# Mixture of experts in a decoder layer: 64-slot blocks for the tokens over 128, a table for gathers two blocks ahead, padding skipped, large tiles aligned

## The chip, the core and the metric

The kernel is one program on one core of a Trainium2 chip. What counts is the time of one execution on the device in microseconds (us). The core's engines run side by side and wait for one another through semaphores: TensorE (PE in the profile; PEld is its loading of stationary operands), VectorE (DVE), ScalarE (ACT), GpSimd (POOL) and SyncE (SP). SP and POOL issue the transfers; SP's go over hardware queues, POOL's indirect ones, which follow a list of row numbers, over a software queue (q0).

## The reference

One decoder layer over 2048 tokens of width 1024, in float32: a norm, one input projection, two groups of attention heads, an output projection, a mixture of 32 experts of hidden width 512 (two of them for each token) and a last norm.

```python
def rms_norm(x, g):
    y = xf * lax.rsqrt(jnp.mean(xf * xf, axis=-1, keepdims=True) + EPS)
    return y * g
...
def hier_moe(xn, w_rg, b_rg, w_re, b_re, w_gate, w_up, w_down):
    pg = jax.nn.softmax(xt @ w_rg + b_rg, axis=-1)
    p_top, g_idx = lax.top_k(pg, 1)                        # 1 of 4 groups
    el_sel = (xt @ w_re + b_re) of the chosen group        # 8 experts
    v2, i2 = lax.top_k(el_sel, TOP_K_IN_GROUP)             # 2 of them
    gates = jax.nn.softmax(v2, axis=-1) * p_top
    ...
    def run_block(args):
        xb, e = args
        h = jax.nn.silu(xb @ w_gate[e]) * (xb @ w_up[e])
        return h @ w_down[e]
    ...
    out = zeros.at[slot_tok].add(ys * slot_gate[:, None])
...
def reference(x, ...):
    n1 = rms_norm(x, norm1_g)
    qkv = n1 @ w_in                                        # 1024 -> 2304
    o_diff = diff_attention(rope(dq), rope(dk), dv, lam, subln_g)
    o_swa = swa_sink_attention(rope(sq), rope(sk), sv, sinks)
    x = x + concatenate([o_diff, o_swa]) @ w_out
    x = x + hier_moe(rms_norm(x, norm2_g), ...)
    return rms_norm(x, final_g)
```

## The kernel before

The program has four stages, one after the other. The input projection multiplies 16 tiles of 128 tokens by `w_in`. Attention follows, then the output projection with the router (`output_projection`), then the experts (`experts`). To come near float32's accuracy with the rounded type `F32R`, each large product is split: a rounded high part and a low part, the rest. `split_product` runs three matmuls, high by low, low by high and high by high (L60 to L62).

In `output_projection`, `choose` finds each token's two experts, `place` computes for each of the 4096 assignments the row of the slot table in DRAM (`slots_d`) to which its token's number, gate and a flag go, and `scatter` writes them there. The flag says that this expert is the later one of the token's two. `block_table` turns the count of each expert into `starts` and `ends`, the first and the last block of 128 slots.

In `experts`, `over_experts` walks over the 32 experts on every engine: first the blocks before an expert's last one, in a loop of run-time length, then the last one with `replaced` set. Beside that last block the weights of the next expert are split in place, in twelve pieces: ScalarE rounds a raw piece to its high part (`highs`, L1840) as soon as TensorE has used the old one, VectorE subtracts to get the low part (`lows`, L1879), and SP then loads the next raw pair (1 MB, `raw_pieces`).

A block goes like this. POOL copies a column of the slot table to `fetch` and gathers 128 rows of the normed input to `x` (`gather`, for the block after). TensorE transposes `x` (`turn_x(b + 1)`, L1943, in the middle of block b), ScalarE and VectorE split it into `xT_hi` and `xT_lo`. TensorE runs the gate product to `g_ps` (24 matmuls of 512 columns), the up product to `u_ps` (48 of 256 columns), the transposes of the hidden rows (`turn_h`, L1951, four) and the down product to `y_ps` (24 of 512). ScalarE takes Silu of the gate (`hid`, L1847) and scales `y` by the gate value in `own` (L1856). POOL adds `y` to the rows of `acc_scratch` in DRAM (`add`, L1729, an accumulating transfer). Padding slots point to rows behind the 2048 real ones.

The last norm is done along the way. When an expert is the later one of a token's two, that token's row is final once its block has been added. So for each block POOL waits for the landing of `add` (`move_on`), sets `own` anew, and fetches those rows (`fetch_whole`, to `whole`); ScalarE sums their squares in the next block (`square`, L1821), POOL makes `rstd` of it (`scale`, L1743 and L1746), VectorE scales them (`normalize`, L1897) and POOL writes them to the output (`store`, L1755). Each engine runs its list in order: what stands behind a waiting instruction waits too. On ScalarE `square` stands ahead of Silu, between `highs(0)` and `highs(1, 2)`.

## Time and profile before

| what | value |
|---|---|
| median of 3 runs | 2106.96 us (2100.74 to 2109.05) |
| the profiled execution | 2109.44 us, its span 2107.5 us |
| TensorE busy | 1989.9 us (94%) |
| VectorE, ScalarE, GpSimd busy | 1323.2, 1157.9, 833.3 us |
| DMA | 420.62 MB, mean 200 GB/s |

The span is the time from the first to the last instruction. Busy time of TensorE is a sum of overlapping matmuls, whose ends are modelled; how far apart they start is the better measure of their cost. In a row of groups there stand the count, the busy time, the mean duration in ns, and the idle time of the engine ahead of them with what ended it. In a row of the timeline there stand the start, the duration, the engine, the line, the operation, what is written and read, and the count. In a row of sums by stretch there stand the length, the busy time (and count) of PE, PEld, DVE, ACT and POOL, the granted share of TensorE's clock (1.00 is 2.4 GHz, 0.50 is 1.2 GHz), the DMA engines' share and GB/s.

### The profile page before, as it was taken

To read this page: it belongs to the slowest core of one execution; us is meant where nothing else is said; L and a number is where in the kernel's file an instruction comes from. 1 tells how busy PE (TensorE), PEld (TensorE's weight loads), DVE (VectorE), ACT (ScalarE), POOL (GpSimd) and SP (SyncE) were. 2 spreads that over 40 slices of the span, in tenths; PEclk is the share of its full clock that TensorE was granted. 3 is DMA by queue.
4 is the path that set the end of the run, shared out by engine and by line. 5 is a ranking of instruction groups with operands and counts; after the bars stand their busy time and mean duration, and the time that the engine had idled before them with its cause. 6 is when DMAs were issued, how large, how long until landed. Compare 5 with 4: busy or idle time off the path is not lost. (4 is left out here: it accounts for less than half of the span.)

```text
span 2107.5 us, 39825 instructions
## 1 busy us (share of the span) xinstructions
PE 1989.9 (94%) x12627; PEld 1696.8 (81%) x12628; DVE 1323.2 (63%) x2411; ACT 1157.9 (55%) x2421; POOL 833.3 (40%) x1024
## 2 busy tenths in 40 slices
PE   7999999979999999989999688999999999999997
PEld 5888888857777787868778577888888888888886
DVE  5333333338888888845565568777776667795763
ACT  4211111128888889853333267666666657674662
POOL 2322222213656644431332344444444434443443
PEclk9999999989999999999999899999999999999999
DMA  7433333365363543224544579988889988997863
GB/s 224 148 117 120 118 120 121 112 182 151 106 171 99 132 107 91 69 70 161 183 137 150 199 269 367 327 283 299 301 287 313 327 266 295 345 373 241 303 209 87
DMA packets 230708, 420.62 MB, mean 200 GB/s; under 512 B 27290, under 2 KB 165146, under 8 KB 206529
## 3 DMA queue, kind: packets, MB, share of 16 engines
q1 hardware_dynamic: 201312, 351.34, 48.8%
q0 software_dynamic: 29296, 68.03, 12.7%
q8 instruction: 54, 0.88, 0.2%
q14 instruction: 46, 0.37, 0.1%
HBM read 344.35 MB, written 110.41 MB: 216 GB/s over the span
## 5 line engine op out<-in xcount | busy, mean ns | idle before, releaser
L742 ACT ACTIVATE prob<-score,nmax 128x512 f32<-128x512 f32 (+3 forms) x464 | 263.8, 578 | 25.8 <-DVE nmax L892 25.4
L60 PE MATMUL proj<-w_in_lo,n1T_hi 128*128 128x512 f32 (+1 forms) x640 | 243.9, 381 | 3.4 <-DVE w_in_lo L245 3.3
L62 PE MATMUL proj<-w_in_hi,n1T_hi 128*128 128x512 f32 (+1 forms) x640 | 238.8, 373 | 0.0
L892 DVE TENSOR_REDUCE nmax<-score 128x2 f32<-128x1024 f32 (+3 forms) x232 | 212.5, 920 | 41.8 <-PE score L940 40.3
L61 PE MATMUL proj<-w_in_hi,n1T_lo 128*128 128x512 f32 (+1 forms) x640 | 238.7, 373 | 0.0
L60 PE MATMUL u_ps<-wu_lo,xT_hi 128*128 128x256 f32 x752 | 216.9, 288 | 0.0
L61 PE MATMUL u_ps<-wu_hi,xT_lo 128*128 128x256 f32 x752 | 213.4, 284 | 0.0
L62 PE MATMUL u_ps<-wu_hi,xT_hi 128*128 128x256 f32 x752 | 213.4, 284 | 0.0
L1879 DVE TENSOR_TENSOR wg_lo<-raw_pieces,wg_hi 128x1024 fp32r<-128x1024 f32 x124 | 148.0, 1221 | 92.3 <-ACT wg_hi L1840 92.3
L807 POOL TENSOR_SCALAR prob<-prob,scale,lam 128x512 f32<-128x512 f32 (+3 forms) x168 | 136.8, 826 | 154.4 <-DVE scale L879 144.8
L264 DVE TENSOR_TENSOR cosx<-proj,rope_sb 128x512 f32<-128x512 f32 (+1 forms) x64 | 37.8, 591 | 213.3 <-PE proj L62 209.5
L60 PE MATMUL y_ps<-wd_lo,hT_hi 128*128 128x512 f32 x376 | 155.5, 414 | 0.0
L1879 DVE TENSOR_TENSOR wd_lo<-raw_pieces,wd_hi 128x1024 fp32r<-128x1024 f32 x128 | 148.0, 1219 | 10.7 <-ACT wd_hi L1863 10.7
L759 ACT COPY aT<-aT_ps 128x512 f32<-128x512 f32 (+3 forms) x232 | 122.2, 527 | 53.0 <-PE aT_ps L957 51.1
L957 PE MATMUL aT_ps<-ident,prob 128*128 128x128 f32 x792 | 131.0, 281 | 18.5 <-DVE prob L898 14.5
L62 PE MATMUL y_ps<-wd_hi,hT_hi 128*128 128x512 f32 x376 | 147.4, 392 | 0.0
L61 PE MATMUL y_ps<-wd_hi,hT_lo 128*128 128x512 f32 x376 | 147.0, 391 | 0.0
L60 PE MATMUL g_ps<-wg_lo,xT_hi 128*128 128x512 f32 x376 | 146.5, 390 | 0.1
L61 PE MATMUL g_ps<-wg_hi,xT_lo 128*128 128x512 f32 x376 | 146.4, 389 | 0.0
L62 PE MATMUL g_ps<-wg_hi,xT_hi 128*128 128x512 f32 x376 | 146.4, 389 | 0.0
L61 PEld LDWEIGHTS u_ps<-wu_hi,xT_lo 128*128 128x128 f32 x752 | 144.7, 192 | 1.8
L60 PEld LDWEIGHTS u_ps<-wu_lo,xT_hi 128*128 128x128 f32 x752 | 144.4, 192 | 1.8
(261 smaller groups left out, 5176.8 us busy)
## 6 DMA issues: line engine op xcount, KB each, us to landing
raw_pieces<-in_w_down SPq DMA_DIRECT2D x64, 1024.0 KB, 10.6
raw_pieces<-in_w_gate SPq DMA_DIRECT2D x62, 1024.0 KB, 8.2
raw_pieces<-in_w_up SPq DMA_DIRECT2D x62, 1024.0 KB, 7.7
qk_scratch<-qkT SPq DMA_DIRECT2D x94, 256.0 KB, 2.6
xT_sb<-in_xT SPq DMA_DIRECT2D x16, 512.0 KB, 5.0
h<-in_x SPq DMA_DIRECT2D x16, 512.0 KB, 6.5
acc_scratch<-h SPq DMA_DIRECT2D x16, 512.0 KB, 3.1
n_scratch<-n SPq DMA_DIRECT2D x16, 512.0 KB, 5.6
```

Source lines behind the costliest of these rows:

```text
L60: pe.matmul(out, hi, w_lo, start=first, stop=False)
L61: pe.matmul(out, lo, w_hi, start=False, stop=False)
L62: return pe.matmul(out, hi, w_hi, start=False, stop=last)
L264: dve.tensor_tensor(cosx[:, slot, 0:heads, :], src, cos.to_broadcast([P, heads, HD]), ALU.mult)
L742: act.activation(prob[:, n % RING, c, 0:w], score[:, n % BUFS, c, 0:w], ACT.Exp, bias=nmax[:, c, n:n + 1], accum_out=part[:, c, n:n + 1]). ...
L759: act.copy(aT[:, u % TURNED, 0:w], aT_ps[:, 0:w]).then_inc(aT_ready, 1)
L807: ins = pool.tensor_scalar(slot[:, 1, :], slot[:, 1, :], scale[:, 1, u:u + 1], lam[:, 5:6], ALU.mult, ALU.mult)
L892: dve.tensor_reduce(nmax[:, :, n:n + 1], score[:, n % BUFS, :, 0:w], AX.X, ALU.max, negate=True).then_inc(max_ready, 1)
L957: mm = pe.transpose(aT_ps[:, n * P:(n + 1) * P], prob[:, u % RING, c, b * P:(b + 1) * P], ident[:, :])
L1879: dve.tensor_tensor(piece(LO, k), raw_piece(raw, k), piece(HI, k), ALU.subtract)\
```

## The change

An expert's first 128 tokens go into one full block, the others into blocks of 64 slots. In `over_experts` the small blocks (`small_block`) run first, the full one (`full_block`) last; the full one takes over the splitting of the next weights. `starts` now counts small blocks alone, and `block_table` also makes `order`, a table on the chip of the slot-table row of every block in the order of running.

In a small block the 64 tokens stand twice in the 128 rows. The low part of one copy and the high part of the other lie side by side as one stationary operand of 128 columns, and `packed_product` runs two matmuls, against the low and the high weights. The two halves of the result are rows that have to be added: for gate and up, ScalarE copies the raw products to SBUF and `fold_parts` multiplies them by `fold` (two identities below one another, 64 columns), which transposes and adds; for `y`, ScalarE scales one half and VectorE scales and adds the other (`y_part`).

POOL reads a block's row from `order` and gathers for the block after the next (`gather_ahead`), behind `add`, and in a full block behind `store`. All indirect transfers skip rows over 2047, and `x` is cleared once. `square` stands behind Silu, and `normalize` behind the first half of `hidden`. The slot table has 31 rows an expert in place of 16. Tiles of three dimensions with 512 elements or more begin at multiples of 512 bytes, and the small ones are moved behind them; the buffer of raw weights keeps its place.

```diff
+def boundary(shape):
+
+    return 512 if len(shape) > 2 and math.prod(shape[1:]) >= 512 else 32
...
+HP = P // 2
+SLOT_BLOCKS = 1 + (SEQ - P) // HP
...
+                    dve.tensor_scalar(block_step[:, :], rank_block[:, :], 1.0, float(E - HP * LISTED), ALU.max, ALU.mult)\
+                        .then_inc(place_step, 1)
+                    dve.wait_ge(place_step, base + 9)
+                    dve.tensor_tensor(dest[:, t, :], block_step[:, :], place_to[:, :], ALU.add).then_inc(place_step, 1)
...
-                    dve.tensor_scalar(nb[0:E, :], nb_i[0:E, :], 1.0, None, ALU.max).then_inc(place_step, 1)
+                    dve.tensor_scalar(nb[0:E, :], nb_i[0:E, :].to_broadcast([E, P]), -2.0, 0.0, ALU.add, ALU.max)\
...
+                    dve.tensor_copy(starts[0:1, :], start_ps[0:1, :])
+                    dve.tensor_tensor(block_at[:, :], start_ps[:, 0:E], consts[:, 1, :], ALU.add).then_inc(place_step, 1)
...
+                    dve.wait_ge(counted, TILES + 3)
+                    dve.tensor_copy(order[0:1, :], row_ps)
...
+        xT = sb("xT", [P, KD, 2 * P], F32R)
+        xT_hi, xT_lo = xT[:, :, 0:P], xT[:, :, P:]
...
+        fold = sb("fold6", [P, HP])
...
-                        one_block(b, e, False, e * SLOT_BLOCKS + b - first, e * SLOT_BLOCKS + b + 1 - first)
-                one_block(last, e, replaced, e * SLOT_BLOCKS + last - first, (e + 1) * SLOT_BLOCKS if replaced else 0)
+                    with eng.Fori(first, last) as n:
+                        small_block(n + e, e, n, last - n)
+                full_block(last + e, e, replaced)
...
+                def gather(b):
+                    row = pool.value_load(order[0:1, b:b + 1] if static(b) else order[0:1, bass.ds(b, 1)],
+                                          min_val=0, max_val=LISTED - 1)
+                    pool.tensor_copy(fetch[:, :], slots[:, bass.ds(within(row), 1), 0].bitcast(I32)).then_inc(fetch_ready, 1)
...
                     pool.indirect_dma_start(x[:, :], None, n2_d,
-                                            bass.IndirectOffsetOnAxis(ap=fetch[:, :], axis=0)).then_inc(x_in, 16)
+                                            bass.IndirectOffsetOnAxis(ap=fetch[:, :], axis=0),
+                                            bounds_check=SEQ - 1, oob_is_err=False).then_inc(x_in, 16)
...
+                                            y[:, :], None, bounds_check=SEQ - 1, oob_is_err=False,
+                                            compute_op=ALU.add).then_inc(own_free, 16)
...
+                    pool.wait_ge(x_in, b * 16 + 32)
                     pool.sem_inc(passed, 1)
-                    gather(b + 1, within(after))
+                    gather(b + 2)
+
+                def small_block(b, e, n, left):
                     add(b)
-                    scale(b)
+                    normal_root(b)
+                    aim_store(b)
+                    gather_ahead(b)
+                    move_on(b)
+                    pool.tensor_copy(own[:, :].bitcast(I32), slots[:, bass.ds(within(left * N_EXPERTS + e), 1), :].bitcast(I32))\
+                        .then_inc(own_ready, 1)
+                    pool.wait_ge(own_ready, b * OWN_STEPS + (OWN_STEPS + 1))
+                    pool.sem_inc(passed, 1)
+                    pool.tensor_copy(own[0:HP, 0:3:2].bitcast(I32), pads[0:HP, 0:3:2].bitcast(I32)).then_inc(own_ready, 1)
+                    pool.wait_ge(own_ready, (b + 2) * OWN_STEPS)
+                    pool.sem_inc(passed, 1)
                     store(b)
+                    fetch_whole(b)
+
+                def full_block(b, e, replaced):
+                    add(b)
+                    normal_root(b)
+                    aim_store(b)
+                    store(b)
+                    if replaced:
+                        gather_ahead(b)
                     move_on(b)
-                    pool.tensor_copy(own[:, :].bitcast(I32), slots[:, bass.ds(within(here), 1), :].bitcast(I32))\
-                        .then_inc(own_ready, 1)
+                    pool.tensor_copy(own[:, :].bitcast(I32), slots[:, bass.ds(within(e), 1), :].bitcast(I32))\
+                        .then_inc(own_ready, OWN_STEPS)
                     fetch_whole(b)
...
+                pool.dma_start(slot[:, 0:3 * N_EXPERTS], listed[:, 0:3 * N_EXPERTS]).then_inc(slots_in, 16)
+                for half in range(2):
+                    pool.dma_start(slot[half * HP:(half + 1) * HP, SMALL], listed[HP:, SMALL]).then_inc(slots_in, 16)
+                for padding in (own, pads):
...
+                pool.memset(x[:, :], 0.0).then_inc(x_cleared, 1)
                 pool.memset(y[:, :], 0.0).then_inc(y_ready, 1)
+                pool.tensor_tensor(fold[:, :], ident[:, 0:HP], ident[:, HP:], ALU.add).then_inc(fold_ready, 1)
                 pool.wait_ge(own_free, 32)
-                gather(0, 0)
+                pool.wait_ge(slots_in, 48)
+                pool.wait_ge(x_cleared, 1)
+                gather(0)
...
+                pool.wait_ge(x_in, 16)
+                pool.sem_inc(passed, 1)
+                gather(1)
...
+                def small_block(b, e, n, left):
+                    act.wait_ge(g_done, b + 1)
+                    act.wait_ge(h_turned, b * 2 + 1)
+                    act.copy(hid[:, :], g_ps[:, :]).then_inc(part_out, 1)
+                    act.wait_ge(y_ready, b + 1)
+                    act.wait_ge(u_done, b * 2 + 1)
+                    act.copy(u_part[:, 0:HALF], u_ps[:, 0, 0:HALF]).then_inc(part_out, 1)
+                    square(b)
+                    act.wait_ge(h_turned, b * 2 + 2)
+                    act.activation(act_g[:, :, :], fold_ps[:, 0:KF, :], ACT.Silu).then_inc(silu_ready, 1)
+                    act.wait_ge(u_done, b * 2 + 2)
+                    act.copy(u_part[:, HALF:], u_ps[:, 1, 0:HALF]).then_inc(part_out, 1)
...
+                    act.wait_ge(own_ready, (b + 2) * OWN_STEPS)
+                    act.activation(y_part[HP:P, :], y_ps[0:HP, :, :].rearrange("p a b -> p (a b)"), ACT.Copy,
+                                   scale=own[0:HP, 1:2]).then_inc(y_scaled, 1)
...
-                    highs(0)
-                    square(b)
-                    highs(1, 2)
+                    highs(0, 1, 2)
                     act.wait_ge(g_done, b + 1)
                     act.wait_ge(h_turned, b * 2 + 1)
                     act.activation(hid[:, :], g_ps[:, :], ACT.Silu).then_inc(silu_ready, 1)
+                    square(b)
                     highs(3, 4, 5)
...
+                def small_hidden(b, half):
+                    ks = slice(2 * half, 2 * half + 2)
+                    up = fold_ps[:, KF:, :] if half == 0 else late_ps
+                    dve.wait_ge(silu_ready, b + 1)
+                    dve.wait_ge(h_turned, b * 2 + (half + 2))
+                    dve.tensor_tensor(act_h[:, ks, :], act_g[:, ks, :], up, ALU.mult).then_inc(hid_ready, 1)
+                    dve.wait_ge(hid_ready, b * 2 + (half + 1))
+                    dve.tensor_copy(hT[:, ks, 0:HP], act_h[:, ks, :]).then_inc(hT_ready, 1)
+                    dve.wait_ge(hT_ready, b * 2 + (half + 1))
+                    dve.tensor_tensor(hT[:, ks, HP:P], act_h[:, ks, :], hT[:, ks, 0:HP], ALU.subtract).then_inc(hT_split, 1)
...
+                def small_block(b, e, n, left):
+                    small_hidden(b, 0)
+                    small_hidden(b, 1)
+                    split_xT(b + 1)
+                    normalize(b)
+                    dve.wait_ge(y_done, b + 1)
+                    dve.wait_ge(y_scaled, n + 1)
+                    dve.scalar_tensor_tensor(out=y[HP:P, :], in0=y_ps[HP:P, :, :].rearrange("p a b -> p (a b)"),
+                                             scalar=own[HP:P, 1:2], in1=y_part[HP:P, :],
+                                             op0=ALU.mult, op1=ALU.add).then_inc(y_ready, 1)
+
...
                     lows(0, 1, 2)
-                    normalize(b)
                     dve.wait_ge(silu_ready, b + 1)
                     hidden(b, 0)
-                    lows(3)
+                    normalize(b)
                     split_hT(b, 0)
                     hidden(b, 1)
-                    lows(4, 5)
+                    lows(3, 4, 5)
                     split_hT(b, 1)
                     split_xT(b + 1)
                     lows(6, 7, 8, 9, 10, 11)
...
+                def packed_product(out, packed, w_hi, w_lo, first, last):
+
+                    pe.matmul(out, packed, w_lo, start=first, stop=False)
+                    return pe.matmul(out, packed, w_hi, start=False, stop=last)
+
+                def fold_parts(out, raw, ks):
+                    for i, k in enumerate(ks):
+                        mm = pe.matmul(out[:, i, :], raw[:, k * P:(k + 1) * P], fold[:, :], start=True, stop=True)
+                    return mm
...
+                            if (half, k) == (1, 3):
+                                pe.wait_ge(part_out, n * 3 + 2)
+                                fold_parts(fold_ps[:, 0:KF, :], hid, range(KF))
+                                fold_parts(fold_ps[:, KF:, :], u_part, range(2)).then_inc(h_turned, 1)
+                    turn_x(b + 1)
+                    pe.wait_ge(part_out, n * 3 + 3)
+                    fold_parts(late_ps, u_part, range(2, KF)).then_inc(h_turned, 1)
+                    pe.wait_ge(y_ready, b + 1)
+                    for k in range(KF):
...
+                        for half in range(2):
+                            cols = slice(half * 512, (half + 1) * 512)
+                            mm = packed_product(y_ps[:, half, :], hT[:, k, 0:P], wd[0][:, k, cols], wd[1][:, k, cols],
+                                                k == 0, k == KF - 1)
+                    mm.then_inc(y_done, 1)
...
+                pe.wait_ge(fold_ready, 1)
                 spin(pe, y_ps[:, 0, 0:P], ident[:, :], 40)
```

TensorE in a block that is not the last of its expert, half way through the up product, before (`ident` is the identity, `hid` the hidden rows):

```order
L61 MATMUL u_ps<-wu_hi,xT_lo 128x256
L62 MATMUL u_ps<-wu_hi,xT_hi 128x256
L1947 ISA
L1951 MATMUL g_ps<-ident,hid 128x128 x2
L60 MATMUL u_ps<-wu_lo,xT_hi 128x256
L61 MATMUL u_ps<-wu_hi,xT_lo 128x256
L62 MATMUL u_ps<-wu_hi,xT_hi 128x256
```

The same place after (`fold` is the pair of identities, `y_part` holds the up product's copies):

```order
L2076 MATMUL u_ps<-wu_lo,xT 128x256
L2077 MATMUL u_ps<-wu_hi,xT 128x256
L2101 ISA
L2081 MATMUL fold_ps<-fold,hid 128x64 x4
L2081 MATMUL fold_ps<-fold,y_part 128x64 x2
L2095 REGISTER_ALU
L2076 MATMUL u_ps<-wu_lo,xT 128x256
L2077 MATMUL u_ps<-wu_hi,xT 128x256
```

Two products stand for three, and six folds for two transposes; two more folds follow the transposes of `x`.

GpSimd in the last block of an expert, before, from the gather to `move_on` (`fetch` are row numbers, `final_at` and `whole_at` those of finished rows):

```order
L1718 COPY fetch<-slots 128x1
L1719 REGISTER_ALU
L1722 DMA x<-n_scratch,fetch 128x1024
L1726 REGISTER_ALU
L1729 DMA acc_scratch<-y,own 2176x1024
L1743 TENSOR_TENSOR var<-ss,power 128x1
L1746 TENSOR_TENSOR rstd<-var,power 128x1
L1751 COPY final_at<-whole_at 128x1
L1752 ISA
L1755 DMA out<-final,final_at 2048x1024
L1760 REGISTER_ALU
L1764 COPY whole_at<-own 128x1
```

After, from the store to `move_on`:

```order
L1803 DMA out<-final,final_at 2048x1024
L1817 REGISTER_ALU
L1760 ISA
L1760 TENSOR_LOAD order
L1760 ISA x2
L1762 ISA
L1762 COPY fetch<-slots 128x1
L1763 REGISTER_ALU
L1766 DMA x<-n_scratch,fetch 128x1024
L1808 REGISTER_ALU
L1812 COPY whole_at<-own 128x1
```

The gather, with the reading of `order` ahead of it, has moved from the head of the block, ahead of the accumulation, to behind the store.

ScalarE at the head of an expert's last block, before (`sq` and `ss` belong to `square`):

```order
L1840 CAST wg_hi<-raw_pieces 128x1024
L1819 ISA
L1820 REGISTER_ALU
L1821 ACTIVATE sq,ss<-whole 128x1024
L1687 REGISTER_ALU
L1840 CAST wg_hi<-raw_pieces 128x1024
L1687 REGISTER_ALU
L1840 CAST wg_hi<-raw_pieces 128x1024
L1846 ISA
L1847 ACTIVATE hid<-g_ps 128x512
```

After:

```order
L1940 CAST wg_hi<-raw_pieces 128x1024
L1729 REGISTER_ALU
L1940 CAST wg_hi<-raw_pieces 128x1024
L1729 REGISTER_ALU
L1940 CAST wg_hi<-raw_pieces 128x1024
L1943 ISA
L1944 ISA
L1945 ACTIVATE hid<-g_ps 128x512
L1901 ISA
L1903 ACTIVATE sq,ss<-whole 128x1024
```

`square` has moved from ahead of Silu of the gate product to behind it.

## Rows read from the trace of the kernel before

**Rows 1.** The page: the span; the gate products with the low weights.

```profile
span 2107.5 us, 39825 instructions
...
L60 PE MATMUL g_ps<-wg_lo,xT_hi 128*128 128x512 f32 x376 | 146.5, 390 | 0.1
```

**Rows 2.** Sums by stretch: length, busy us (x) by engine, clock, DMA share, GB/s.

```profile
60.00:460.00 400.00, 390.76 (x1980) 325.91 (x1978) 129.74 (x262) 73.86 (x136) 117.63 (x121) 0.99 0.41 125
940.00:1180.00 240.00, 232.72 (x1205) 192.73 (x1203) 134.94 (x518) 81.83 (x243) 62.83 (x87) 0.98 0.46 149
1226.00:2093.00 867.00, 851.49 (x5071) 755.22 (x5069) 612.41 (x654) 566.61 (x701) 379.35 (x468) 1.00 0.86 293
```

**Rows 3.** Waits of PE, 1226 to 2093 us: us in all, times, longest.

```profile
PE g_ps L1951 <- DVE hid L1903: 14.7, 11, 2.9
```

**Rows 4.** Timeline of PE, 1700 to 1719 us: start, us, instruction, count.

```profile
1700.06 1.04 PE L1943 MATMUL xT_ps<-ident,x 128*128 128x128 f32 x8
...
1706.64 0.39 PE L60 MATMUL g_ps<-wg_lo,xT_hi 128*128 128x512 f32 x1
...
1711.86 0.39 PE L62 MATMUL g_ps<-wg_hi,xT_hi 128*128 128x512 f32 x1
1712.08 0.28 PE L60 MATMUL u_ps<-wu_lo,xT_hi 128*128 128x256 f32 x1
...
1716.28 0.28 PE L62 MATMUL u_ps<-wu_hi,xT_hi 128*128 128x256 f32 x1
...
1718.05 1.04 PE L1943 MATMUL xT_ps<-ident,x 128*128 128x128 f32 x8
```

**Rows 5.** Timeline of PE, the router's product of one tile.

```profile
1121.68 1.95 PE L1446 MATMUL small_ps<-w_router_sb,n2T 128*128 128x36 f32 x16
```

**Rows 6.** Groups of instructions, 1226 to 2093 us: busy, mean ns, idle before.

```profile
L1831 ACT CAST hT_hi<-u_ps 128x256 fp32r<-128x256 f32 x47 | 17.5, 372 | 28.1 <-PE u_ps L1951 28.1
```

**Rows 7.** DMA issues, us to landing last: 1600 to 1660, then 1390 to 1402.

```profile
acc_scratch<-y,own POOLq DMA_INDIRECT x4, 11.6
...
whole<-acc_scratch,whole_at POOLq DMA_INDIRECT x3, 7.6
x<-n_scratch,fetch POOLq DMA_INDIRECT x3, 8.7
...
acc_scratch<-y,own POOLq DMA_INDIRECT x1, 6.2
```

**Rows 8.** Timeline of ACT at 1637.9 us, idle before it in brackets.

```profile
1637.91 1.06 ACT L1821 ACTIVATE sq<-whole 128x1024 bf16<-128x1024 f32 x1 [2.10 <-DMA whole<-acc_scratch,whole_at]
```

**Rows 9.** Timeline of PE, first and last of 23 and of 9 products.

```profile
305.43 0.39 PE L61 MATMUL proj<-w_in_hi,n1T_lo 128*128 128x512 f32 x1
...
310.56 0.40 PE L62 MATMUL proj<-w_in_hi,n1T_hi 128*128 128x512 f32 x1
...
1119.06 0.40 PE L60 MATMUL proj<-wo_lo,mixT_hi 128*128 128x512 f32 x1
...
1120.93 0.40 PE L62 MATMUL proj<-wo_hi,mixT_hi 128*128 128x512 f32 x1
```

**Rows 10.** Timeline of POOL at the start of the experts.

```profile
1212.73 0.18 POOL L1718 COPY fetch<-slots 128x1 int32<-128x1 int32 x1 [5.22 <-DMA own<-in_empty]
```

**Rows 11.** Timelines of DVE and POOL, 1619 to 1640 us.

```profile
1619.17 3.49 DVE L1879 TENSOR_TENSOR wg_lo<-raw_pieces,wg_hi 128x1024 fp32r<-128x1024 f32 x3
...
1619.38 1.44 POOL L1746 TENSOR_TENSOR rstd<-var,power 128x1 f32<-128x1 f32 x1
...
1639.42 0.57 POOL L1746 TENSOR_TENSOR rstd<-var,power 128x1 f32<-128x1 f32 x1
```

**Rows 12.** Timeline of PE, and the sums of 1312 to 1320 us.

```profile
1294.81 1.04 PE L1943 MATMUL xT_ps<-ident,x 128*128 128x128 f32 x8
...
1316.44 1.48 PE L1943 MATMUL xT_ps<-ident,x 128*128 128x128 f32 x6
...
1312.00:1320.00 8.00, 5.75 (x31) 5.39 (x31) 6.35 (x8) 4.88 (x6) 3.02 (x4) 0.79 1.02 352
```

214 lines of the change are left out of this document (131 added, 83 removed).

## The prediction

> **What bounds the kernel now.** I read the page first (span, number of blocks), then the sums of busy time by stretch, then the waits of TensorE in the longest stretch, then one block of that stretch row by row, and last the transfers around it. The page gives a span of 2107.5 us in an execution of 2109.4 us, so 2 us lie outside the span; the median of the runs shown is 2106.96 us, 0.1% less. It also counts 376 gate products with the low weights, eight to a block: 47 blocks of 128 slots [rows 1]. The router, worked out on the drawn inputs, sends 80 to 168 tokens to each of the 32 experts, over 128 to 15 of them and over 192 to none. So 32 blocks are last blocks, with weights to replace beside them, and 15 are extra.
>
> By stretches, TensorE is busy for 391 of 400 us in the input projection, 233 of 240 in the output projection and 851 of 867 in the experts, at a granted clock of 0.98 to 1.00, that is at 2.4 GHz [rows 2]. In the experts the profile gives TensorE one wait of weight: 14.7 us in 11 pieces of at most 2.9 us, for `hid` [rows 3]. So a block costs what TensorE needs for it. Its rows in an undisturbed block: from the transposes of one block to those of the next 1718.05 - 1700.06 = 18.0 us; 24 gate products of 512 columns start 23 intervals apart in 5.22 us, 0.227 us each; 36 up products of 256 columns, 35 intervals in 4.20 us, 0.120 us each [rows 4]. Hence gate 24 x 0.227 = 5.45, up 48 x 0.120 = 5.76, down 24 x 0.227 = 5.45, and 1.34 us for the transposes and changes between them. 47 x 18.0 = 846 us; the blocks take 865.5 us from transposes to transposes, so 19.5 us are stalls.
>
> **The change part by part.** *Packed blocks.* The 15 extra blocks have at most 64 real slots; the new block puts the high and the low part of 64 tokens side by side in one stationary operand and runs it against low and high weights: two products in place of three. Gate 16 x 0.227 = 3.63, up 32 x 0.120 = 3.84, down 3.63 us: 11.1 in place of 16.66. Added are eight fold products of 64 columns in plain float32. The nearest row is the router's product, also plain float32, with 36 columns: its eight products appear as 16 records, which follow one another by (1.95 - 0.28) / 15 = 0.111 us [rows 5]. So a fold costs 2 x 0.111, eight cost 1.8 us; I take that, though 64 columns might take longer: twice that at most, if the time went with the columns (3.2 us), and 0.9 us if a fold were one record. The 1.34 us of transposes and changes stay. A packed block is thus 11.1 + 1.8 + 1.34 = 14.2 us (13.3 to 15.7), 3.8 us less; 15 of them give **-57 us** (-71 to -34).
>
> What hides the rest of that block? Between the folds and the down products stand ScalarE copies of at most 0.37 us for 256 columns [rows 6] and six VectorE operations of 128 columns. The up products after the first folds (8 x 0.120), the eight transposes (1.04 at most [rows 4]) and the first four of the eight down products of a half cover them; if `square` came late, each microsecond of it would fall on TensorE, since Silu stands behind it on ScalarE.
>
> *Order on GpSimd.* Before, the gather for the next block stands ahead of `add`; now a gather for two blocks on stands behind `add` and, in a full block, behind the store, and `move_on`, `own` and the fetch of `whole` are queued behind it. That gather waits for the transposes of the next block, some 12 us into a full block. On a busy queue a transfer takes 11.6 us from issue to landing for `add`, 7.6 for `whole` and 8.7 for the gather of `x`; a quiet `add` takes 6.2 [rows 7]. From a block's start: `add` issued about 2 us in, landed at 14; the gather issued by about 15; `whole` issued by 17 and landed at 25, 7 us into the next block. Before, with no gather between, `whole` is issued at 15 and landed at 23, 5 us into the next block, and `square`, which stands ahead of Silu there, waited for it (2.10 us in one such block [rows 8]). Now `square` stands behind Silu, and has until about 7 us. Both moved by two microseconds, so I keep the 19.5 us of stalls: **0** (-11 if the shorter transfers of skipped padding remove them, +20 if the fetch is the later one by 1.3 us in each of the 16 passages from a full block to a full block).
>
> *Alignment.* In the built program the input weights start at byte 17056 of a partition and the output weights at 188384, both 32 past a multiple of 64; the expert weights start at a multiple of 64. Same helper, same shapes: the input projection's products follow one another by 5.13 us / 22 = 0.233 us and the output projection's by 1.87 / 8 = 0.234 [rows 9], against 0.227 above. After the change all start at multiples of 512. If the start is the cause, 1536 products save 0.006 us each, 9.5 us, and 768 save 0.007, 5.4 us. Nothing but these rows speaks for the cause, and between the ends 0 and -15 I take **-10 us**, since both stretches are TensorE's for 97%.
>
> *Start of the experts.* The slot table grows from 16 to 31 rows an expert and its loads from one of 0.79 MB to three of 1.52 MB together, with two memsets and one addition ahead of the first gather. Before, that gather's index copy waits 5.22 us for the table and for `own` behind it, and TensorE has nothing to do meanwhile but warm up [rows 10]. 0.9 times the bytes more: **+5 us** (2 to 8). The longer block table (some twelve small VectorE operations and one more product) counts nothing, since the stage ends only when the last scatters have landed, which are issued beside it; without that cover it would cost some 3. One more VectorE operation in each of 16 `place` chains: **+1 us** (0 to 5). A full block's TensorE work is unchanged.
>
> Sum against the execution's own time: 2109.4 - 57 + 0 - 10 + 5 + 1 = **2048 us**, and 2046 against the median.
>
> **The rivals.** *1. GpSimd is slowed where its work was moved.* The gather, `own` and the fetch now run late in a full block, beside the long run of VectorE subtractions with two operands in SBUF. The trace has such a meeting: `rstd` takes 1.44 us beside a run of three such subtractions, and 0.57 us without one [rows 11]. Three of these on the chain to `whole` are 2.6 us; over 16 passages from full block to full block 42 us: 2090. Against it: other GpSimd rows beside the same run keep their length. The Trainium skill, SBUF — State Buffer, section "Who interferes with whom", says that a VectorE instruction with two SBUF inputs contends with a GpSimd instruction that reads SBUF and that the one that came second fully blocks; by that, every copy of the chain would wait, and the time would be this rival's. The trace agrees in part: 1.44 against 0.57 us.
>
> *2. Slower than before: the chain of accumulate, gather and fetch sets the pace of full blocks.* The worst passage before is from 1294.81 to 1316.44, 21.6 us, and in its last 8 us the clock granted was 0.79 on the mean, a part of it at 1.2 GHz, after TensorE had waited [rows 12]. If the gather in front of `whole` adds its 8.7 us to each chain, all 32 full blocks run at 21.6: 691 + 15 x 14.2 = 904 us against 865.5, and 2109.4 + 38.5 - 10 + 6 = 2144. It is slower from a mean of 20.5 us on. Against it: half the full blocks follow a packed one, where the queue is quiet.
>
> *3. The packed block isn't TensorE's.* `add`, landing, `own`, the two-step scaling of `y` (a ScalarE and then a VectorE pass) and the next `add` are some 16.5 us in a busy stretch (11.6 from issue to landing [rows 7], and some 5 for the rest); if packed blocks took that, 15 x 2.3 = 35 us: 2083. If they gained nothing, 2109.4 - 10 + 6 = 2105, no change. Against it: these steps may run under the next block, whose down products alone need `y`'s buffer.
>
> *4. Alignment is not the cause of 0.233.* 2058, within the forecast's range.
>
> **How the numbers follow.** What can be told from no change here is about 0.5%, 10 us. The forecast with its own bounds (2022 to 2070, short of all ends at once, rival 4 in it) has 0.68; rival 1 0.12; rival 2 0.05; rival 3 0.10, of which 0.04 with no gain at all; and 0.05 that it is better than 2022, the stalls and folds both coming out at their low ends. The range takes in the forecast, rival 3 and rival 1 up to its own figure: 2022 to 2090; what it leaves out is rival 2, the rest of 1 and 3, and the better end. Faster by over 0.5% 0.90, within 0.5% 0.05, slower 0.05.
>
> **What would show it.** In the profile after: 32 x 8 gate products with three and 15 x 8 with two terms; transposes 18.0 us apart for full and 14.2 for packed blocks; fold records 0.11 us apart; 512-column products of the input projection 0.227 us apart. A wait of TensorE for `hT` in packed blocks would show rival 3; GpSimd copies of over 0.5 us ahead of `whole` with `square` waiting rival 1. I am wrong if `square` begins later than 7 us into most full blocks, or if folds take 0.4 us each.

## The result and the profile after

The changed kernel takes 2084.54 us (median of 5 runs, 2075.7 to 2089.51) beside 2106.96 us before: ratio 0.9898, 95% interval 0.9881 to 0.9916. The forecast was 2048 us, range 2022 to 2090: right in sign and inside the range, but the gain is 22 us where some 60 were expected. The profiled execution has a span of 2082.6 us against 2107.5 [rows 1]. Cut at the first and last product of each stage, the two traces differ so:

| stretch (us) | before | after | difference | forecast |
|---|---|---|---|---|
| input projection | 428.0 | 423.6 | -4.4 | -10 with the output projection |
| to the first product of the output projection | 492.2 | 488.4 | -3.8 | 0 |
| output projection | 240.4 | 239.8 | -0.6 | (above) |
| to the first gate product | 45.1 | 51.8 | +6.7 | +6 |
| experts, first gate to last down product | 867.4 | 844.6 | -22.8 | -57 |
| before the first and behind the last of these | 34.4 | 34.4 | 0 | 0 |

So the experts are where most of the gain went missing. The two kernels' traces are one execution each. The page of the changed kernel, first the span, then the group of the accumulating DMAs that GpSimd issues (`add`; busy, mean ns, idle before and what ended it), then one of the down products, and last the group of `add` in the kernel before:

```profile
span 2082.6 us, 39849 instructions
...
L1774 POOL DMA_INDIRECT acc_scratch<-y,own x47 | 143.9, 3062 | 96.7 <-ACT y L1955 79.7
...
L65 PE MATMUL y_ps<-wd_lo,hT 128*128 128x512 f32 x256 | 109.6, 428 | 31.1 <-DVE hT L1989 31.1
```

```profile
L1729 POOL DMA_INDIRECT acc_scratch<-y,own x47 | 91.1, 1937 | 83.5 <-issue 83.5
```

There are 256 = 32 x 8 down products with the low weights from full blocks, as expected; the issue of `add` takes 3062 ns on the mean, where it took 1937. The waits of TensorE in the experts (us in total, times, longest), which answer to [rows 3]:

```profile
PE y_ps L65 <- DVE hT L1989: 31.1, 46, 2.7
PE g_ps L2081 <- ACT y_part L1927: 7.6, 5, 2.6
PE y_ps L2076 <- DVE hT L2014: 1.0, 5, 0.2
```

The wait for `hid` is gone. TensorE now waits 31.1 us for `hT` in full blocks (L65), and only 1.0 us in packed ones (L2076). The 7.6 us for `y_part` are five waits in packed blocks for ScalarE's second copy of the up product, which stands behind `square` and Silu. Next, TensorE's timeline of a packed block, gate to next gate (start, us, instruction, count), which answers to [rows 4]:

```profile
1680.55 0.39 PE L2076 MATMUL g_ps<-wg_lo,xT 128*128 128x512 f32 x1
...
1684.18 0.28 PE L2076 MATMUL u_ps<-wu_lo,xT 128*128 128x256 f32 x1
...
1687.05 1.00 PE L2081 MATMUL fold_ps<-fold,hid 128*128 128x64 f32 x8
1687.89 0.61 PE L2081 MATMUL fold_ps<-fold,y_part 128*128 128x64 f32 x4
1688.31 0.36 PE L2076 MATMUL u_ps<-wu_lo,xT 128*128 128x256 f32 x1
...
1689.34 1.04 PE L2063 MATMUL xT_ps<-ident,x 128*128 128x128 f32 x8
1690.22 0.56 PE L2081 MATMUL g_ps<-fold,y_part 128*128 128x64 f32 x4
1690.58 0.48 PE L2076 MATMUL y_ps<-wd_lo,hT 128*128 128x512 f32 x1
...
1694.34 0.39 PE L65 MATMUL g_ps<-wg_lo,xT 128*128 128x512 f32 x1
```

Gate 3.63 us, and the whole block 1694.34 - 1680.55 = 13.79 us. The first six folds appear as 12 records in 1.26 us, 0.105 us each, the last two take 0.36. Nine of the 15 packed blocks take 13.8 us, the others 14.1 to 18.6: 222.7 us in all for what took 273.2. But the 32 full blocks, counted at 18.0 us and 594.4 us in all before, now take 18.7 at the least (the very last, with nothing to replace, 18.0) and 622.2 in all. Two sums of a full block that follows a full block, before and after (stretch, length, busy us of PE, PEld, DVE, ACT and POOL with counts, granted clock, DMA share, GB/s):

```profile
1242.54:1260.69 18.15, 18.15 (x110) 16.05 (x109) 17.47 (x19) 15.79 (x20) 8.34 (x8) 1.00 0.96 336
```

```profile
1464.96:1483.72 18.76, 18.30 (x109) 15.95 (x108) 17.65 (x19) 16.06 (x19) 7.93 (x10) 1.00 1.00 364
```

In such a block VectorE has little to spare: it was busy for 17.47 of 18.15 us before. The prediction never looked at that row. What VectorE does in a full block of the changed kernel that starts at 1608.0 us, around the two halves of `hT`:

```profile
1619.58 0.42 DVE L1989 TENSOR_TENSOR hT<-g_ps,hT 128x256 fp32r<-128x256 f32 x1 [0.79 <-ACT hT L1913]
...
1620.25 1.22 DVE L1978 TENSOR_TENSOR wg_lo<-raw_pieces,wg_hi 128x1024 fp32r<-128x1024 f32 x1
1621.39 2.37 DVE L1978 TENSOR_TENSOR wu_lo<-raw_pieces,wu_hi 128x1024 fp32r<-128x1024 f32 x2
1623.68 0.41 DVE L1989 TENSOR_TENSOR hT<-u_ps,hT 128x256 fp32r<-128x256 f32 x1
```

Three low parts of the next expert's weights, 3.4 us, stand between the halves; before, the first of them stood ahead of the first half. The down products, which begin 12.2 us into an undisturbed block in both kernels, last 6.5 us in place of 5.8. And the chain on GpSimd in the same block, with ScalarE's `square` of this block and the next:

```profile
1610.24 1.85 POOL L1774 DMA_INDIRECT acc_scratch<-y,own  x1 [3.43 <-ACT y L1955]
1616.54 0.18 POOL L1789 TENSOR_TENSOR var<-ss,power 128x1 f32<-128x1 f32 x1 [4.45 <-ACT sq L1903]
...
1619.73 1.07 POOL L1803 DMA_INDIRECT out<-final,final_at  x1 [2.20 <-DVE final L1996]
1620.79 0.72 POOL L1762 COPY fetch<-slots 128x1 int32 x1
1622.50 1.05 POOL L1766 DMA_INDIRECT x<-n_scratch,fetch  x1 [0.99 <-DMA acc_scratch<-y,own]
...
1624.06 0.19 POOL L1845 COPY own<-slots 128x3 int32 x1 [0.25 <-POOL whole_at L1812]
1624.92 1.02 POOL L1782 DMA_INDIRECT whole<-acc_scratch,whole_at  x1 [0.68 <-issue]
```

```profile
1615.30 1.06 ACT L1903 ACTIVATE sq<-whole 128x1024 bf16<-128x1024 f32 x1 [1.03 <-DMA whole<-acc_scratch,whole_at]
...
1635.20 1.06 ACT L1903 ACTIVATE sq<-whole 128x1024 bf16<-128x1024 f32 x1 [1.80 <-DMA whole<-acc_scratch,whole_at]
```

This is a ring: `square`, root, normalization, store, gather, `own`, fetch, landing, next `square`. One turn takes 1635.20 - 1615.30 = 19.9 us, and the fetch lands 27 us behind the start of its block. A block of 18.7 us is shorter than that, so `square` slips to 8 us of the next block, where it delays the normalization, and so the next turn.

A third thing stands out. In six full blocks `add` is issued for 7.5 us. GpSimd and VectorE in one of them:

```profile
1281.15 7.56 POOL L1774 DMA_INDIRECT acc_scratch<-y,own  x1 [3.40 <-ACT y L1955]
```

```profile
1279.23 4.62 DVE L1978 TENSOR_TENSOR wd_lo<-raw_pieces,wd_hi 128x1024 fp32r<-128x1024 f32 x4
1283.77 3.49 DVE L1978 TENSOR_TENSOR wg_lo<-raw_pieces,wg_hi 128x1024 fp32r<-128x1024 f32 x3
```

VectorE's subtractions run without a gap to 1287.3 us, and the issue ends 1.5 us later. A quiet one takes 1.6 us. The six blocks behind these take 21.2, 17.5, 18.6, 17.6, 21.9 and 16.1 us, together 20 us more than undisturbed blocks of 18.7 and 13.8 us.

So there were three theories: **A**, VectorE's order costs each full block 0.7 us; **B**, the blocked `add` makes the stalls; **D**, which took shape after the first runs, the ring with the gather in it is longer than a block. (C, E, F and G in the expectations are rivals named there.)

### The profile page after: what moved, and what is told of

Read it like the earlier page. It is cut to its first block and busy times, and to the rows that moved or that the text cites. A ratio compares the mean times of both kernels' runs of the same rounds, so it can differ in the third digit from the quotient of the medians.

```text
span 2082.6 us, 39849 instructions
## 1 busy us (share of the span) xinstructions
PE 1935.8 (93%) x12329; PEld 1646.0 (79%) x12330; DVE 1344.3 (65%) x2479; ACT 1166.8 (56%) x2436; POOL 868.4 (42%) x1044
## 5 line engine op out<-in xcount | busy, mean ns | idle before, releaser
L65 PE MATMUL proj<-w_in_lo,n1T_hi 128*128 128x512 f32 (+1 forms) x640 | 242.8, 379 | 3.5 <-DVE w_in_lo L250 3.4
L1774 POOL DMA_INDIRECT acc_scratch<-y,own x47 | 143.9, 3062 | 96.7 <-ACT y L1955 79.7
L962 PE MATMUL aT_ps<-ident,prob 128*128 128x128 f32 x792 | 130.6, 280 | 18.7 <-DVE prob L903 14.9
L65 PE MATMUL u_ps<-wu_lo,xT 128*128 128x256 f32 x512 | 147.3, 288 | 0.0
L1978 DVE TENSOR_TENSOR wu_lo<-raw_pieces,wu_hi 128x1024 fp32r<-128x1024 f32 x124 | 145.8, 1216 | 0.0
L66 PE MATMUL u_ps<-wu_hi,xT 128*128 128x256 f32 x512 | 144.8, 283 | 0.0
L67 PE MATMUL u_ps<-wu_hi,xT 128*128 128x256 f32 x512 | 144.8, 283 | 0.0
L191 ACT CAST qkT<-qkt_ps 128x512 fp32r<-128x512 f32 (+1 forms) x62 | 31.3, 508 | 196.6 <-PE qkt_ps L424 189.6
L359 POOL TENSOR_TENSOR roped<-roped,cosx 128x512 f32<-128x512 f32 (+1 forms) x56 | 61.6, 1100 | 191.3 <-DVE roped L273 191.3
L65 PEld LDWEIGHTS proj<-w_in_lo,n1T_hi 128*128 128x128 f32 x640 | 121.4, 190 | 24.0 <-issue 3.9
L980 PE MATMUL o_ps<-v_sb,aT 128*128 128x128 f32 x1088 | 136.9, 277 | 1.7 <-ACT o_swa L779 1.6
L65 PE MATMUL y_ps<-wd_lo,hT 128*128 128x512 f32 x256 | 109.6, 428 | 31.1 <-DVE hT L1989 31.1
L67 PEld LDWEIGHTS proj<-w_in_hi,n1T_hi 128*128 128x128 f32 x640 | 121.4, 190 | 21.4
```

The costliest lines, as they stand in the source:

```text
L65: pe.matmul(out, hi, w_lo, start=first, stop=False)
L66: pe.matmul(out, lo, w_hi, start=False, stop=False)
L67: return pe.matmul(out, hi, w_hi, start=False, stop=last)
L359: pool.tensor_tensor(roped[:, s, head:head + heads, :], roped[:, s, head:head + heads, :], cosx[:, n % 2, 0:heads, :], ALU.add).then_inc(r ...
L962: mm = pe.transpose(aT_ps[:, n * P:(n + 1) * P], prob[:, u % RING, c, b * P:(b + 1) * P], ident[:, :])
L980: mm = pe.matmul(o_ps[:, i % 2 * DV:(i % 2 + 1) * DV], aT[:, u % TURNED, b * P:(b + 1) * P], v[:, h % 2, j // P + b, :], start=(u == FIRST ...
```

## The experiments

Ratios below are to the kernel before, with 95% intervals.

**VectorE's old place for one low part (theory A).**

```diff
                     hidden(b, 0)
+                    lows(3)
                     normalize(b)
                     split_hT(b, 0)
                     hidden(b, 1)
-                    lows(3, 4, 5)
+                    lows(4, 5)
```

> Edit: in a full block VectorE does the fourth of the next expert's twelve low parts between the first half of hid and the normalization again, so only two, no longer three, stand ahead of the second half of hT. Theory A (the order on VectorE costs each full block 0.7 us: in the changed kernel the down products start 12.2 us into the block as before, but last 6.5 instead of 5.8 us, and TensorE waits 31.1 us for hT in 46 places): the shortest full blocks with replaced weights go from 18.7 to 18.0 or 18.1 us, the wait for hT falls under 10 us, packed blocks and the long adds stay; 31 x 0.65 = 20 us less than the changed kernel, 2064 us (2057 to 2071). Rival B (the blocked add of GpSimd, up to 7.5 us in place of 1.9, makes all the loss; VectorE's order is only where it shows): under 5 us, 2080 to 2087 us, and the shortest full blocks stay at 18.7.

Measured: 2104.11 us, 0.9999 (0.998 to 1.0017): 20 us slower than the changed kernel, outside both expectations. Its shortest full blocks take 18.0 us, as A said, and no `add` takes over 2.7 us, so B can't be what is lost here. What is lost shows in one group of ScalarE, `square` and its wait for the fetch (busy, mean ns, idle before), in the changed kernel and in this one, and in TensorE's wait for the copy behind `square` in packed blocks, 7.6 us in the changed kernel:

```profile
L1903 ACT ACTIVATE sq<-whole 128x1024 bf16<-128x1024 f32 x48 | 50.7, 1056 | 48.2 <-DMA whole<-acc_scratch,whole_at 48.1
```

```profile
L1903 ACT ACTIVATE sq<-whole 128x1024 bf16<-128x1024 f32 x48 | 50.6, 1055 | 91.6 <-DMA whole<-acc_scratch,whole_at 91.5
```

```profile
PE g_ps L2082 <- ACT y_part L1927: 24.3, 13, 3.3
```

The normalization is 1.1 us later (behind the low part), and store, gather, `own` and fetch follow it: in a full block without a stall the fetch is issued at 18.5 us, in the changed kernel at 16.6, and the block ends 0.7 us earlier. Behind it stand the packed blocks, where `square` comes ahead of Silu; there it begins as late as 11 us, and these 15 take 249.5 us in place of 222.7; the full ones come down only from 622.2 to 613.0. That is theory D.

**VectorE waits for the add (theory B), first attempt, alone and with the edit above.**

```diff
                                             compute_op=ALU.add).then_inc(own_free, 16)
+                    pool.sem_inc(issued, 1)
...
+                    dve.wait_ge(issued, b + 1)
                     lows(0, 1, 2)
```

> Edit: in a full block VectorE waits, ahead of the first low part of the next expert, until GpSimd has issued the accumulating DMA (one more semaphore, counted up behind that instruction); nothing else. Theory B (in the changed kernel VectorE's subtractions stand without a gap from 0.3 us before the add to 6.1 us behind its start, and the add's issue ends 1.5 us after that run ends: it can't begin while the run lasts; the late landing then makes own, whole and the y of the next block late): no add takes over 4.3 us, their mean falls from 3062 to under 2400 ns, no packed block is over 15 us (now up to 18.6) and full blocks over 19.6 become rare; 20 to 34 us less of stalls, less up to 10 us that VectorE loses by waiting: 2060 us (2050 to 2072). Rival C (the long adds are the DMA queue's or the bounds test's, and VectorE has no part): adds of 7.5 us stay, VectorE waits for them, and the time is 2084 to 2100 us.

> Both edits of the two kernels before together. If A and B are two separate losses, their gains add: 2084 - 20 - 24 = 2040 us (2028 to 2055), shortest full blocks 18.0 to 18.2 and packed blocks 13.8 us. If VectorE, 17.5 us busy in a full block that follows a full block, is the bound there, the wait for the add costs what the order gives: no better than the better of the two alone, 2055 to 2065.

Measured: 2079.87 us, 0.986 (0.983 to 0.9891), and with both edits 2105.22 us, 0.9993 (0.9975 to 1.0011). Nothing follows for B from these: the counting instruction ran while the issue was still going on, VectorE never stopped, and seven adds of 7.5 us are in the trace of the first. Its time is in neither of the two ranges expected. The second repeats the loss of the kernel above, outside both of its ranges.

**The alignment taken back.**

```diff
-    return 512 if len(shape) > 2 and math.prod(shape[1:]) >= 512 else 32
+    return 32
```

> Edit: the changed kernel with every tile at multiples of 32 bytes again, nothing else. If alignment is what took 7.7 us off the input projection (its end went from 455.2 to 447.4 us in the two traces), that stage ends at 455 us again, its products start 0.233 us apart, and the time is 2092 us (2088 to 2096); the output projection, where the two traces show no gain, stays. If something else did it, the stage still ends at 447 us.

Measured: 2081.19 us, one execution, inside the changed kernel's 2075.7 to 2089.51. The expectation was wrong: with the input weights at their old byte 17056, input products still follow one another by (306.70 - 304.89) / 8 = 0.226 us, and the stage takes 422.4 us:

```profile
304.89 0.39 PE L65 MATMUL proj<-w_in_lo,n1T_hi 128*128 128x512 f32 x1
...
306.70 0.39 PE L67 MATMUL proj<-w_in_hi,n1T_hi 128*128 128x512 f32 x1
```

The output products did go back to 0.234 us. What the input projection gained therefore doesn't hang on the start of its weights. The diff also allocates the normalized rows earlier (byte 164512 here, 181024 before); no run moves these alone.

**The fetch ahead of the gather (theory D).** In a full block:

```diff
                     store(b)
-                    if replaced:
-                        gather_ahead(b)
                     move_on(b)
...
                     fetch_whole(b)
+                    if replaced:
+                        gather_ahead(b)
```

> Edit: in a full block GpSimd issues the fetch of whole ahead of the gather for two blocks on, not behind it; nothing else. Theory D (a loop sets the pace from full block to full block: square, root, normalization, store, gather, own, fetch, landing, next square; in the changed kernel square at 6.2 us of a block, normalization 8.9, store 11.1, gather 14.1, own 15.7, fetch 16.6, landed at 26 to 27, so 20 us a turn against 18.7 us a block; in the kernel with the other VectorE order the normalization is 1.1 us later, all of it follows, and the time is 20 us more though its shortest full blocks take 18.0 us): the fetch is issued at 15.4 us at the latest (13.5 behind a packed block) and lands by 23, square begins at 6.2 us in nearly all full blocks, they take 18.7 to 19.5 us and packed ones 13.8 to 14.5; 37 us of stalls less: 2048 us (2040 to 2062). Rival E (the transfers, not the order of their issue, are the limit): the gather, issued later, lands after the transposes want it, TensorE waits for x, and the time is 2075 to 2095.

Measured: 2053.94 us, 0.9761 (0.9744 to 0.9777): 31 us less than the changed kernel by this one edit, within what D expected. GpSimd in a full block that starts at 1276.3 us, then `square` and its wait over all blocks:

```profile
1287.75 1.06 POOL L1803 DMA_INDIRECT out<-final,final_at  x1 [2.20 <-DVE final L1996]
1289.58 1.10 POOL L1812 COPY whole_at<-own 128x1 int32<-128x1 int32 x1 [0.76 <-DMA acc_scratch<-y,own]
...
1291.96 1.07 POOL L1782 DMA_INDIRECT whole<-acc_scratch,whole_at  x1
1293.04 0.20 POOL L1762 COPY fetch<-slots 128x1 int32 x1
1294.10 1.16 POOL L1766 DMA_INDIRECT x<-n_scratch,fetch  x1 [0.87 <-issue]
```

```profile
L1903 ACT ACTIVATE sq<-whole 128x1024 bf16<-128x1024 f32 x48 | 50.6, 1055 | 9.8 <-DMA whole<-acc_scratch,whole_at 9.7
```

The fetch is issued 15.6 us into the block, waits now for the landing of `add` and no longer for a gather, and lands at 22 to 25. The wait of `square` falls from 48.1 to 9.7 us, and full blocks with weights to replace take 18.7 to 19.7. No `add` takes over 2.7 us in this trace, though nothing was done about them, so some of the 31 us may be theirs: up to the 20 us that stand in the six blocks behind the long adds above.

**Fetch first and VectorE's order.**

> Both: the fetch ahead of the gather, and VectorE's order with the fourth low part ahead of the normalization. Theory D: with the loop under 18 us the order gives what it could not give alone: full blocks 18.0 to 18.2 us, packed 13.8: 2084 - 37 - 20 = 2028 us (2020 to 2045). If the loop still limits with the normalization 1.1 us later, no better than the fetch alone: 2048 or more. If VectorE, 17.5 us busy in a full block behind a full block, limits, 18.2 us in those blocks and the same sum within 4 us.

Measured: 2055.1 us, 0.9768 (0.9752 to 0.9784): no better than the fetch alone. The full blocks came down to 583.3 us, 19.7 less than there, but the packed ones rose from 211.2 to 232.3, by a new wait of TensorE:

```profile
PE xT_ps L2064 <- DMA x<-n_scratch,fetch: 17.1, 11, 3.5
PE y_ps L65 <- DVE hT L1989: 3.9, 7, 0.8
```

The gather, now last in the queue, is issued at 18 to 19 us and mostly lands at 27 to 29, and a packed block wants `x` 8.8 us from its start.

**VectorE waits for the add, second attempt, alone and with the two edits.** The counting is done by a small GpSimd instruction behind the issue:

```diff
+                    pool.memset(mark[:, :], 0.0).then_inc(issued, 1)
```

> Edit: the changed kernel with VectorE waiting, ahead of the first low part of a full block, for a small GpSimd instruction that stands behind the add (in the run before with such a wait the counting instruction ran while the add was still going on, VectorE never stopped, and adds of 7.5 us stayed: nothing was decided). Theory B (an add can't begin while VectorE's subtractions follow one another without a gap): VectorE stops 2.6 us after the add's start, the add ends by 4.3 us, none is longer; the mean falls from 3062 ns to under 2500; 10 to 25 us less: 2068 us (2058 to 2078), since the loop of theory D stays. Rival C (VectorE has no part in it): adds of 7.5 us stay, now with VectorE idle beside them, 2090 us or more.

> All three edits: the fetch first, the VectorE order, and VectorE's wait for the add. In the kernel with the other VectorE order alone no add took over 2.7 us, so there should be little left to gain: within 5 us of the kernel with the first two edits if long adds stay away there, 5 to 15 us faster if they come back when blocks no longer stall; slower by up to 10 us if the wait costs VectorE time in full blocks behind full blocks, where it has 0.7 us to spare.

Measured: 2084.55 us, 0.99 (0.9872 to 0.9927), and with all three 2075.25 us, 0.9878 (0.9848 to 0.9909). One block of the first, GpSimd and VectorE:

```profile
1607.93 4.15 POOL L1776 DMA_INDIRECT acc_scratch<-y,own  x1 [3.41 <-ACT y L1958]
1611.55 0.65 POOL L1779 MEMSET mark<- 128x1 f32 x1
```

```profile
1606.00 4.62 DVE L1981 TENSOR_TENSOR wd_lo<-raw_pieces,wd_hi 128x1024 fp32r<-128x1024 f32 x4
1612.33 3.50 DVE L1981 TENSOR_TENSOR wg_lo<-raw_pieces,wg_hi 128x1024 fp32r<-128x1024 f32 x3 [1.71 <-POOL mark L1779]
```

The mechanism of B holds: VectorE's run ends at 1610.6, the issue ends 1.5 us later, no issue takes over 4.2 us, and the mean falls from 3062 to 2506 ns. Its price can't be read: the time is that of the changed kernel, in neither of the ranges expected. In the profiled execution, the longest of seven (2095.21 us), the packed blocks take 209.7 us in place of 222.7, but the full ones 644.8 in place of 622.2, with a new wait of TensorE for what VectorE does behind its own wait:

```profile
PE g_ps L2075 <- DVE hid L2005: 27.9, 20, 2.6
```

With all three edits the wait makes the time 20 us longer than the two without it, twice what was expected at most.

**The gather's index prepared ahead (on top of fetch first and VectorE's order), and two variants.** The index of the gather is read and copied ahead of the wait for the add's landing (`aim_gather`, taken out of `gather`); the first variant puts VectorE's sixth low part, in place of the fourth, out of the way of `hT`; the second puts the fetch ahead of the store in packed blocks. The diffs are against the changed kernel; the first and the third kernel also have VectorE's order from the run of theory A, and the second and the third the edit of the first on GpSimd:

```diff
                     store(b)
                     if replaced:
-                        gather_ahead(b)
+                        pool.wait_ge(x_in, b * 16 + 32)
+                        pool.sem_inc(passed, 1)
+                        aim_gather(b + 2)
                     move_on(b)
...
                     fetch_whole(b)
+                    if replaced:
+                        gather(b + 2)
```

```diff
-                    lows(3, 4, 5)
+                    lows(3, 4)
                     split_hT(b, 1)
                     split_xT(b + 1)
-                    lows(6, 7, 8, 9, 10, 11)
+                    lows(5, 6, 7, 8, 9, 10, 11)
```

```diff
+                    fetch_whole(b)
                     store(b)
-                    fetch_whole(b)
```

> Edit: the kernel with the fetch first and the other VectorE order, and in a full block the index of the gather for two blocks on is read and copied ahead of the wait for the add's landing, so that only the gather's DMA stands behind the fetch. There the gather was issued 2.5 us behind the fetch (18.1 to 19.2 us into a block), landed at 27 to 29 and TensorE waited 17.1 us for x in 11 packed blocks, which ate the 20 us that the full blocks had won. Theory F (only the lateness of x stands in the way): the gather is issued 1.5 us earlier, the wait for x falls under 8 us, full blocks stay at 18.0 to 18.3 us on the mean, packed ones fall from 15.5 to under 14.9: 2044 us (2036 to 2050). Rival G (the gather lands when the queue lets it, whenever it is issued): 2053 to 2058.

> Edit: as the kernel before, but VectorE's order is that of the changed kernel with the sixth low part behind the second half of hT and the split of x, so that two low parts stand ahead of that half and the normalization stays early. If the order in front of hT alone is what costs 0.7 us: full blocks 18.0 us. If VectorE's time is the bound in a full block behind a full block (17.6 us busy and 1.1 us of waits for the root and for ScalarE's hT, which this order leaves open): these 16 stay at 18.7 us and the others, behind packed blocks, take 18.0: 2042 to 2052 us.

> Edit: as the first kernel of these, and in a packed block the fetch of whole is issued ahead of the store. Its landing comes 2 us earlier in the full block behind a packed one, where square now begins at 7 to 8 us in place of 6.2: these blocks, 18.0 to 19.1 us, come to 18.0 to 18.3: 5 us less than the first kernel, 2038 us (2030 to 2046). If the store behind the fetch comes to hold up the next normalization: no gain.

Measured: 2046.14 us, 0.9727 (0.9704 to 0.9749); 2038.72 us, 0.9687 (0.9668 to 0.9705); 2035.36 us, 0.9665 (0.9644 to 0.9685). The first is as theory F said, the wait for `x` falling from 17.1 to 10.9 us (8 were hoped for). The second beat its expectation: full blocks behind full blocks take 18.1 us, not 18.7, so VectorE's time isn't the bound at that length. The third has the lowest median, 3 us under the second, which these runs don't tell apart: all full blocks take 18.0 or 18.1 us (576.3 in all), packed ones 218.7, and TensorE's only wait in the experts is

```profile
PE xT_ps L2073 <- DMA x<-n_scratch,fetch: 9.0, 6, 2.6
```

and a full block behind a full block reads

```profile
1241.20:1259.20 18.00, 18.00 (x109) 16.04 (x108) 17.56 (x19) 15.95 (x20) 8.95 (x11) 1.00 1.00 365
```

TensorE is busy throughout, and so are the DMA engines (a share of 1.00).

**The alignment alone.** The kernel before, with the large tiles of the input projection and the output weights at multiples of 64 bytes:

> Edit: the kernel before, and only its large tiles of the input projection and of the output weights set to multiples of 64 bytes, tile order and all else untouched. In the changed kernel with its alignment taken back the output products went back to 0.234 us but the input products stayed at 0.227 us, with the weights at their old byte 17056 and the normalized rows moved from byte 181024 to 164512, both 32 past a multiple of 64. If the start of the normalized rows matters only so high up: the input products come to 0.227 us here, the output products too, and the time is 4 to 10 us under the kernel before (2096 to 2102 us). If it is the order of the tiles and not the start: the input products stay at 0.232 and the gain is 0 to 5 us.

Measured: 2099.22 us, 0.9961 (0.9946 to 0.9976), a gain of 8 us (5 to 11). The input projection takes 423.1 us, as in the changed kernel, its products (306.33 - 304.73) / 7 = 0.229 us apart:

```profile
304.73 0.39 PE L66 MATMUL proj<-w_in_hi,n1T_lo 128*128 128x512 f32 x1
...
306.33 0.40 PE L67 MATMUL proj<-w_in_hi,n1T_hi 128*128 128x512 f32 x1
```

The output products are 0.232 us apart, where the changed kernel has 0.227. The trace places some 5 of the 8 us in the input projection. So multiples of 64 bytes are one way to that stage's gain; what the alignment taken back left of it must come from the other places of that stage's tiles, the normalized rows' among them, which no run shows by itself.

## Why the prediction was wrong

- **Packed blocks, 14.2 us: right.** They are TensorE's and take 13.8 us, the folds and the changes between the parts each some 0.2 us less than taken. Rival 3 is out: the wait for `hT` in them is 1.0 us. The 7.6 us that they wait for ScalarE's copy are a late `square`, which falls on TensorE there as the prediction said.
- **"A full block's TensorE work is unchanged": the first step that failed.** The work is, the block isn't. The diff moved the normalization and one low part on VectorE, and this got no term at all: 18.7 us in place of 18.0, 31 x 0.7 = 22 us. With one low part fewer ahead of the second half of `hT` (the runs with VectorE's order changed) the shortest blocks are back at 18.0 or 18.1 us. VectorE's 17.47 of 18.15 us before was the warning.
- **"Both moved by two microseconds, so I keep the 19.5 us of stalls: 0": the second.** Over the lengths of 18.7, 18.0 and 13.8 us, the blocks of the changed kernel have 844.9 - (31 x 18.7 + 18.0 + 15 x 13.8) = 40 us of stalls. Between the same products, the kernel before has 867.6 - 47 x 18.0 = 21.6, so the term is +19 and not 0, close to the upper end that the prediction gave it. The step compared one passage with one passage, and had the fetch land at 25 us; in the block shown it lands at 27. `square` begins later than 7 us in 14 of the 32 full blocks, which is not yet the "most" of the prediction's own sign. Each late `square` makes the next fetch late, and a ring of 19.9 us can't follow blocks of 18.0 or 18.7. Issued ahead of the gather, the fetch gave 31 us back. This is rival 2's mechanism, at a price under rival 2's.
- **What the 40 us are made of** stays open in part: how much is the ring's and how much the long adds'. The blocks behind the six long adds hold 20 of them, while the run with VectorE's old order alone shows the ring at work without a long `add`. Some 6 us of the 40 are the clock's, at one remove: four times in the experts, within 2 us behind a wait of TensorE of 1.5 to 2.6 us, the granted clock falls to 0.50 (1.2 GHz) for 3.4 us, and down products there follow one another by 0.43 us in place of 0.23; in the kernel before it falls twice.
- **How the two hang together.** The two losses are not apart: giving VectorE its order back alone lost 20 us, since the fetch came 1.9 us later and the block ended 0.7 us earlier. With the fetch first, the gather prepared and the packed block's fetch ahead of its store, that order is worth what it should be, and the experts take 794.8 us, under the 867.4 - 57 = 810 of the forecast.
- **Rival 1** named a real mechanism, and looked for it in small copies of GpSimd. Those did grow: 25 of the 46 copies of `fetch` in the experts take 0.7 to 1.1 us, as the one shown between store and gather does, and 12 of 47 took 0.6 us or more before; that is some 16 us in all over copies of 0.2, and only a part of it in the ring of a full block. It sits at `add` as well, which waits for a turn of VectorE. Its price could not be told apart by a run: the one edit that shortened the adds cost as much elsewhere.
- **Alignment, -10: half right.** -4.4 and -0.6 us in these two stages, and 8 us (5 to 11) done alone, of which a part lies outside them. [rows 9] rightly showed slow products, but the start of the weights isn't what makes them slow in the input projection. In the output projection products 0.227 in place of 0.234 us apart should give 5 us, and one trace can't tell: the other runs with the changed kernel's code and alignment in that stage show it 236.6 to 242.3 us long. The 3.8 us between the two stages stay open.
- **Start of the experts, +6: right**, 6.7.

## What to carry to other kernels

Before a step is called hidden, add up the ring it stands in, from a wait to the same wait one iteration on, and compare the turn with the iteration: a ring that is longer than a block eats gains made anywhere else. In a queue with several transfers, issue first the one whose landing starts the next turn, and prepare the indices of the others while something else is waited for. And price every instruction that a diff moves on an engine that is over 95% busy in some block, even where another engine seems to be the bound.

## What the runs showed of the hardware

- The issue of an accumulating DMA on GpSimd takes 1.6 us alone. Beside a run of VectorE's subtractions with both operands in SBUF it ends some 1.5 us behind the end of one of them or of the run, as if it could begin only at a turn between two: 1.9 or 2.6 us with the first or second turn, 4.15 and 7.5 where it gets none before the run ends. With VectorE held for it, none is over 4.2 us. The Trainium skill, SBUF — State Buffer, section "Who interferes with whom", says that a VectorE instruction with two SBUF inputs contends with a GpSimd instruction that reads SBUF; by its section "Summary: rules for kernel authors" the second one to issue fully blocks until the first finishes. The trace agrees in so far as GpSimd is blocked, but not on the end: in the adds of 7.5 us five more subtractions of the run go ahead of it. VectorE, in the other direction, shows no delay while the issue runs: its subtractions keep their 1.22 us. Which turn an `add` gets could not be told: adds that began at the same 2.3 us into a block came out at 1.9 or at 7.5.
- A counting instruction of GpSimd's queue that stands behind the issue of an indirect DMA runs while that issue is still going on (VectorE passed its wait some 5 us before the issue ended); a memset executed by GpSimd itself marked its end.
- Plain float32 products of 64 columns appear as two records 0.105 us apart, those of 36 columns as two 0.111 us apart [rows 5]: the greater width did not lengthen them here.
